# Output weights loaded during the merge, experts' results scaled and added by the scatter, expert rows in pairs

## The edit

Three parts. (1) The first two row blocks of w_out, the router's weights and the second norm's gain are loaded during the merge into SBUF of their own, and the other six blocks of w_out go through the ring of three. (2) `project_out` also stores x2 to DRAM (`sum_rows`). `route` makes, with three bf16 parts of each gate, a gate per slot. `experts` scales its result by that gate and scatters it with an addition onto `sum_rows`, each scatter waiting for the one before. `finish` reads only `sum_rows`, all eight tiles at once, norms in place and stores. (3) The expert weights are laid out so that a partition holds two neighbouring rows: packets of w1 and w3 are 4 KB in place of 2 KB, and w2 is loaded by one DMA per wave. The transposes take every other column to match.

```diff
+class OutFirst:
+    def load(self, sp):
+        for k in range(RING):
+            sp.dma_start(self.raw[:, k, :], self.w_rows[k]).then_inc(self.raw_loaded, DMA)
+        ... w_router (2 DMAs), b_router (2 DMAs) ...
+        sp.dma_start(self.gain_row[:, :], self.gain.to_broadcast([P, D])).then_inc(self.router_loaded, DMA)
 # merge, sync engine
             for s in range(RING):
                 load_gates(s, s)
+            out_first.load(sp)
 # project_out, sync engine
+            for k in range(RING, RING + W_RING):
+                load_w(k)
...
             for s in range(RING):
                 load_x(s, s)
+            for k in range(RING + W_RING, KT):
+                load_w(k)
...
             def store_h2(t, s):
+                sp.wait_ge(added, RING + t + 1)
+                sp.dma_start(sum_tiles[ds(t, 1)].rearrange("a p d -> p (a d)"), row(x2, t)).then_inc(summed, DMA)
 # route, vector engine, ahead of the table's last steps
+            flat_gates = gates[:, :, :].rearrange("p k t -> p (k t)")
+            then(dve.tensor_copy(gate_parts[:, 0, :], flat_gates))
+            then(dve.tensor_tensor(gate_rest[:, 0, :], flat_gates, gate_parts[:, 0, :], ALU.subtract))
+            ... the same for parts 1 and 2 ...
+            for part in range(GATE_PARTS):
+                ins = dve.tensor_tensor(in_block_gate[:, part, :, :], in_block[:, :, :],
+                                        bc(gate_parts[:, part, :], [P, TOPK * TT, BLOCKS], 2), ALU.mult)
+            ins.then_inc(parts_ready, 1)
 # route, tensor engine: 48 matmuls; then ScalarE copies ps to slot_gate
+            for part in range(GATE_PARTS):
+                for j in range(TOPK * TT):
+                    last = pe.matmul(ps[:, 4, 0:BLOCKS], at_slot[:, j, :], in_block_gate[:, part, j, :], ...)
 # expert weights
-        self.w1 = w1.rearrange("e (w k p) f -> e w p k f", k=2, p=P)
-        self.w2 = w2.rearrange("e (w k p) f -> e w k p f", k=2, p=P)
+        self.w1 = w1.rearrange("e (w p k) f -> e w p (k f)", k=2, p=P)
+        self.w2 = w2.rearrange("e (w p k) f -> e w p k f", k=2, p=P)
 # experts
-                pool.indirect_dma_start(out=y_rows, out_offset=bass.IndirectOffsetOnAxis(ap=scatter_dst[:, n:n + 1], axis=0),
-                                        in_=y_out[:, s, :], in_offset=None, bounds_check=TOPK * SEQ - 1, oob_is_err=False).then_inc(scattered[s], DMA)
+                if n > 0:
+                    pool.wait_ge(scattered[1 - s], DMA * ((n + 1) // RING))
+                pool.indirect_dma_start(out=sum_rows, out_offset=bass.IndirectOffsetOnAxis(ap=gather_src[:, n:n + 1], axis=0),
+                                        in_=y_out[:, s, :], in_offset=None, bounds_check=SEQ - 1, oob_is_err=False,
+                                        compute_op=ALU.add).then_inc(scattered[s], DMA)
-                act.activation(y_out[:, n % RING, :], banks(ps, 5, 2), ACT.Copy).then_inc(y_ready, 1)
+                act.activation(y_out[:, n % RING, :], banks(ps, 5, 2), ACT.Copy, scale=slot_gate[:, n:n + 1]).then_inc(y_ready, 1)
-                    last = pe.transpose(ps[:, k // 4, (k % 4) * P:(k % 4 + 1) * P], x_rows[:, s, k * P:(k + 1) * P], c.ident[:, :])
+                    last = pe.transpose(ps[:, k // 4, (k % 4) * P:(k % 4 + 1) * P], x_rows[:, s, every_other(k)], c.ident[:, :])
 # finish, new body
+            for t in range(TT):                      # sync engine
+                load(sp, t)
+            for t in range(TT):
+                sp.wait_ge(scaled, t + 1)
+                sp.dma_start(out_tiles[t], total[:, t, :]).then_inc(stored, DMA)
+            for t in range(TT):                      # scalar engine
+                act.wait_ge(loaded[t], DMA)
+                act.activation(squares[:, :], total[:, t, :], ACT.Square, accum_out=sum_sq[:, t:t + 1]).then_inc(squared, 1)
+                act.wait_ge(squared, t + 1)
+                ...
+                act.activation(root[:, t:t + 1], sum_sq[:, t:t + 1], ACT.Sqrt, bias=eps[:, :], scale=1.0 / D).then_inc(root_done, 1)
+            for t in range(TT):                      # vector engine
+                dve.wait_ge(root_done, t + 1)
+                dve.reciprocal(rstd[:, t:t + 1], root[:, t:t + 1]).then_inc(rstd_done, 1)
+                dve.wait_ge(rstd_done, t + 1)
+                dve.scalar_tensor_tensor(out=total[:, t, :], in0=total[:, t, :], scalar=rstd[:, t:t + 1], in1=gain_row[:, :],
+                                         op0=ALU.mult, op1=ALU.mult).then_inc(scaled, 1)
```

More of the change, by code:

```diff
@@ L75 @@
 UNUSED = 1 << 16
+GATE_PARTS = 3
 Constants = namedtuple("Constants", "ident ident_bf ones tri tri_after tri_before causal_bf")
@@ L1466, in load_first, with __init__, merge @@
             self.load(sp, s, s)
-def merge(nc, c, ps, weights, gates, gated, square_sum, gain, ya_hi, ya_lo, merged):
+class OutFirst:
+    NL = N_GROUPS + NE
+    def __init__(self, nc, ctx, at, w_out, gain, w_group, b_group, w_expert, b_expert):
+        held = Places(nc, at)
+        self.nc = nc
+        self.raw = held.sb("out_first", [P, RING, D])
+        self.gain_row = held.sb("gain2_row", [P, D])
+        self.w_router = held.sb("w_router", [P, KT, self.NL])
+        self.b_router = held.sb("b_router", [P, self.NL])
+        self.w_rows = w_out.rearrange("(k p) c -> k p c", p=P)
+        self.gain, self.w_group, self.b_group, self.w_expert, self.b_expert = gain, w_group, b_group, w_expert, b_expert
+        self.raw_loaded = ctx.enter_context(nc.semaphore("out_first_loaded"))
+        self.router_loaded = ctx.enter_context(nc.semaphore("router_loaded"))
+    def load(self, sp):
+        for k in range(RING):
+            sp.dma_start(self.raw[:, k, :], self.w_rows[k]).then_inc(self.raw_loaded, DMA)
+        with self.nc.allow_non_contiguous_dma(reason="narrow router weights"):
+            sp.dma_start(self.w_router[:, :, 0:N_GROUPS], self.w_group.rearrange("(k p) g -> p k g", p=P)).then_inc(self.router_loaded, DMA)
+            sp.dma_start(self.w_router[:, :, N_GROUPS:], self.w_expert.rearrange("(k p) g -> p k g", p=P)).then_inc(self.router_loaded, DMA)
+            sp.dma_start(self.b_router[:, 0:N_GROUPS], self.b_group.to_broadcast([P, N_GROUPS])).then_inc(self.router_loaded, DMA)
+            sp.dma_start(self.b_router[:, N_GROUPS:], self.b_expert.to_broadcast([P, NE])).then_inc(self.router_loaded, DMA)
+        sp.dma_start(self.gain_row[:, :], self.gain.to_broadcast([P, D])).then_inc(self.router_loaded, DMA)
+def merge(nc, c, ps, weights, out_first, gates, gated, square_sum, gain, ya_hi, ya_lo, merged):
     KA, KW = weights.KA, weights.KW
@@ L1623, in _, with project_out @@
                     dve.tensor_tensor(out, gate[:, s, 0, :], gate[:, s, 1, :], ALU.add).then_inc(added, 1)
-def project_out(nc, c, ps, w_out, x, merged, x2, gain, w_group, b_group, w_expert, b_expert, h2_rows, logits):
+def project_out(nc, c, ps, first, x, merged, x2, h2_rows, sum_rows, logits):
     W_RING = 3
@@ L1645, in project_out @@
         x_tile = sb("x_tile", [P, RING, D])
-        w_router = sb("w_router", [P, KT, NL])
-        b_router = sb("b_router", [P, NL])
-        gain_row = sb("gain2_row", [P, D])
+        w_router, b_router, gain_row = first.w_router, first.b_router, first.gain_row
         sum_sq = sb("sum_sq2", [P, TT])
@@ L1674, in project_out, with raw_row @@
         x_tiles = x[0].rearrange("(t p) d -> t p d", p=P)
-        w_rows = w_out.rearrange("(k p) c -> k p c", p=P)
         h2_tiles = h2_rows.rearrange("(t p) d -> t p d", p=P)
+        sum_tiles = sum_rows.rearrange("(t p) d -> t p d", p=P)
+        summed = sem("x2_stored")
         block = ctx.enter_context(nc.Block())
+        def raw_row(k):
+            return first.raw[:, k, :] if k < RING else w_raw[:, (k - RING) % W_RING, :]
         def tiles(eng, body):
@@ L1700, in _, with load_w @@
         def _(sp):
[L1701 to L1709, removed]
+            def load_w(k):
+                n = k - RING
+                if n >= W_RING:
+                    sp.wait_ge(w_lo_done, k - W_RING + 1)
+                sp.dma_start(w_raw[:, n % W_RING, :], first.w_rows[k]).then_inc(w_loaded[n % W_RING], DMA)
+            for k in range(RING, RING + W_RING):
+                load_w(k)
             for s in range(RING):
@@ L1730, in _ @@
                 sp.wait_ge(stored[s], DMA * (TT // RING) + DMA)
+            sp.wait_ge(summed, DMA * TT)
         @block.scalar
@@ L1753, in body @@
                     turn_out(t - 1)
-            high(0, 0)
             for k in range(KT):
-                act.wait_ge(w_loaded[k % W_RING], DMA * (k // W_RING) + DMA)
-                act.activation(w_hi[:, k, :], w_raw[:, k % W_RING, :], ACT.Copy).then_inc(w_hi_done, 1)
+                n = k - RING
+                if n < 0:
+                    act.wait_ge(first.raw_loaded, DMA * RING)
+                else:
+                    act.wait_ge(w_loaded[n % W_RING], DMA * (n // W_RING) + DMA)
```

(166 more changed lines are left out.)

20 lines of the change are left out of this document (11 added, 9 removed).

## What the kernel has to compute

```python
x = x + hybrid_mixer(rmsnorm(x, norm_mix_g), ...)      # ends in: merged @ w_out
h = rmsnorm(x, norm_ffn_g)
# router: softmax over 4 groups, best group; in it the best 2 of 8 experts
gate = g_w * e_w                                        # one gate per token and choice
for each expert e, on the rows of its tokens:
    out = (silu(xb @ w1[e]) * (xb @ w3[e])) @ w2[e]     # w1, w3: 1024 x 512, w2: 512 x 1024
x = x + sum over the 2 choices of gate * out
return rmsnorm(x, final_g)
```

## The kernel as it stood

| | us |
|---|---|
| median of 3 runs (lowest, highest) | 1923.06 (1921.79, 1924.86) |
| the profiled execution's own time | 1928.23 |
| its span | 1926.4 |
| TensorE busy | 1668.2 (87%) |
| VectorE busy | 1108.5 (58%) |
| ScalarE busy | 866.3 (45%) |
| GpSimd busy | 410.5 (21%) |
| DMA, mean over the span | 160 GB/s, 307.29 MB |

### Profiler output for the unedited kernel

One profiled execution on the slowest core, in us unless ns is written; L12 is line 12 of the kernel. 1 busy time (PEld: TensorE's weight loads), 2 busy tenths in 40 slices (PEclk: granted clock), 3 DMA queues, 4 the chain that ended last, 5 costly groups with the idle time before them and its releaser, 6 DMA issues. The chain is left out here.

```text
span 1926.4 us, 20195 instructions
## 1 busy us (share of the span) xinstructions
PE 1668.2 (87%) x7766; PEld 1337.1 (69%) x7766; DVE 1108.5 (58%) x1038; ACT 866.3 (45%) x928; POOL 410.5 (21%) x235
## 2 busy tenths in 40 slices
PE   6999997889888998677799889649999999999950
PEld 5788886767677786444478668548888888888840
DVE  5100013555555565588653243379998888888836
ACT  5221113545454332222231132147887777777833
POOL 2122124222230421454333100011111111111100
PEclk9999998999989999787799989769999999999985
DMA  4222311000111210110323142369999999999935
GB/s 144 88 96 91 99 55 25 24 20 22 44 45 33 55 44 11 27 29 22 91 87 100 62 145 87 136 219 361 384 388 378 378 375 378 373 374 378 367 127 220
DMA packets 197672, 307.29 MB, mean 160 GB/s; under 512 B 28480, under 2 KB 98112, under 8 KB 197584
## 3 DMA queue, kind: packets, MB, share of 16 engines
q1 hardware_dynamic: 184336, 274.61, 41.1%
q0 software_dynamic: 9216, 16.80, 2.3%
q10 hardware_dynamic: 4032, 14.68, 1.9%
HBM read 285.03 MB, written 37.78 MB: 168 GB/s over the span
## 5 line engine op out<-in xcount | busy, mean ns | idle before, releaser
L2270 DVE TENSOR_TENSOR weights_lo<-weights_raw,weights_hi 128x2048 fp32r<-128x2048 f32 x192 | 436.4, 2291 | 70.2 <-ACT weights_hi L2211 67.4
L2211 ACT ACTIVATE weights_hi<-weights_raw 128x2048 fp32r<-128x2048 f32 x192 | 366.0, 1920 | 132.2 <-DMA weights_raw<-in_w 75.3
L249 PE MATMUL ps<-h_hi,w_hi 128*128 128x512 f32 x768 | 312.8, 407 | 1.2 <-PEq L692 1.2
L249 PE MATMUL ps<-h_lo,w_hi 128*128 128x512 f32 x768 | 307.8, 401 | 0.0
L249 PE MATMUL ps<-h_hi,w_lo 128*128 128x512 f32 x768 | 306.9, 400 | 0.0
L409 POOL TENSOR_TENSOR w_lo<-w_raw,w_hi 128x1024 fp32r<-128x1024 f32 x48 | 117.1, 2440 | 386.0 <-ACT w_hi L405 385.5
L249 PEld LDWEIGHTS ps<-h_hi,w_lo 128*128 128x128 f32 x768 | 146.8, 191 | 36.1
L249 PEld LDWEIGHTS ps<-h_hi,w_hi 128*128 128x128 f32 x768 | 147.4, 192 | 33.6 <-issue 1.3
L249 PEld LDWEIGHTS ps<-h_lo,w_hi 128*128 128x128 f32 x768 | 147.2, 192 | 31.8
L2339 PE MATMUL ps<-weights_hi,x_hi 128*128 128x512 f32 x512 | 161.7, 397 | 0.0
L2339 PE MATMUL ps<-weights_lo,x_hi 128*128 128x512 f32 x512 | 158.9, 392 | 0.0
(11 more groups left out here) (312 smaller groups left out, 2920.8 us busy)
## 6 DMA issues: line engine op xcount, KB each, us to landing
weights_raw<-in_w SPq DMA_DIRECT2D x384, 512.0 KB, 7.0
w_raw<-in_w_in SPq DMA_DIRECT2D x48, 512.0 KB, 3.9
gate<-gate_rows SPq DMA_DIRECT2D x16, 512.0 KB, 4.2
y_tile<-y_rows SPq DMA_DIRECT2D x8, 1024.0 KB, 8.0
gate_rows<-stage ACTq DMA_DIRECT2D x10, 512.0 KB, 2.6
x_all<-in_x SPq DMA_DIRECT2D x8, 512.0 KB, 7.1
silu_z<-stage ACTq DMA_DIRECT2D x8, 512.0 KB, 2.6
z_chunk<-silu_z SPq DMA_DIRECT2D x8, 512.0 KB, 4.1
```

Source lines behind the costliest of these rows:

```text
L249: ins = pe.matmul(out[n], a, b[n], start=opens, stop=closes)
L2211: act.activation(weights.hi[:, s, :, :], weights.raw[:, r, :, :], ACT.Copy).then_inc(w_hi_done[s], 1)
L2270: dve.tensor_tensor(weights.lo[:, s, :, :], weights.raw[:, r, :, :], weights.hi[:, s, :, :].bitcast(F32), ALU.subtract).then_inc(w_lo_done ...
```

## Timing with the edit

The kernel now needs 0.55% less time.

The changed kernel takes 1911.86 us (median of 8 runs, 1907.56 to 1917.9) against 1922.84 us before (8 runs, 1921.16 to 1924.86): ratio 0.9945, 95% interval [0.9931, 0.9959]. That is 11 us less, where 32.5 us less had been forecast, and outside the forecast range of 1876 to 1910 us. The profiled executions span 1911.9 and 1926.4 us, 14.5 us apart, 3.5 us more than the medians.

What follows compares the result with a forecast made beforehand. The prediction took TensorE to bound the experts, the largest stretch, with DMA engines just as full. Its terms, 30 + 6.5 + 2 - 2 - 4 = 32.5 us less, gave 1890 us, range 1876 to 1910.

Steps and rivals of the forecast that it cites:

- The experts: larger packets win, adding scatters take some back, 2 us won: Experts' stage: larger weight packets win part of some 5 us, adding scatters take some back; 2 us won.
- The strongest way to the other side: adding scatters, weights late, 1.5 us per expert: Experts: slow adding scatters on full DMA engines delay weights, costing 48 us, about 1939 us; chance of slower 0.10.
- Larger packets win a part: Experts: larger weight packets may win part of some 5 us that TensorE loses over the late experts.
- The final stage, 30 us less: End of kernel: additions and four-deep ring removed, all eight loads issued at once; 26 us estimated, 30 us less.
- The last scatter, 2 us more: Scatter before the final stage, 8.9 us from issue to GpSimd's release: adding may lengthen it by 2 us.
- routing, 4 us more: Routing: eight more VectorE operations ahead of the gather's indices, costing 4 us.
- The output projection, 6.5 us less: Output projection: earlier loads save 2.5 us on first weight, 3 us on merged_lo, 1 us by earlier full clock.
- The clock: Output projection: an earlier full clock saves 1 us more.

## Review

### Why the prediction was wrong

The forecast was 1890 us; 1911.9 was measured. The main cause is that the experts' scatter with an addition takes twice the DMA engines' time of a plain one, in the stage where those engines are already full. With the addition left out the kernel took 1884.6 us in place of 1911.9, 27 us less, and with the weights in their old layout 1887.9 in place of 1924.8; with two plain scatters in place of the adding one it took 1915.3 us. Some 25 of the 27 us are in the experts' stage (599.0 against 574.3 us), the rest at the end, where the last scatter takes longer.

- *The experts: larger packets win, adding scatters take some back, 2 us won.* This is the step that failed, by the size of one term. The stage took 22.2 us more (576.8 to 599.0 us): in single profiles the addition cost 33.3 us on the old layout of the weights, and the larger packets took back 11.1. The prediction called TensorE the bound, as it was busy in all of a 150 us window, and said in the same paragraph that the DMA engines were just as full (1.03, 383 GB/s) and that an adding scatter reads what it writes; but it gave that read no price and set it off against the packets. With both engines full, what was added to the DMA's work came out as time. A size could have been worked out beforehand: the 2048 result rows are 8.4 MB, and one more pass of them at 383 GB/s is 22 us, an estimate. 24.7 was measured with the new layout. Why it is 33.3 with the old one was not found out. The other stretches together gave 6 us more than forecast; without that luck the miss would have been larger.
- *The strongest way to the other side: adding scatters, weights late, 1.5 us per expert.* The mechanism was the one that acted; 24.7 us over 32 experts is 0.77 us per expert, half of that. It stood as a rival, with 0.10 for a slower kernel, and not as a term of the sum. With the old layout of the weights the addition cost 1.04 us per expert (33.3 / 32), and the kernel, at 1924.8 us, was no faster than before (1923.2 beside it) in spite of all the rest.
- *Larger packets win a part.* Right in kind, and larger than counted where it met the addition: with the pairs undone the kernel took 1924.8 us in place of 1911.9; with the addition left out as well, 1887.9 against 1884.6. The pairs of rows are worth 3 us when the DMA just keeps up, and 13 when it doesn't.
- *The final stage, 30 us less.* 31.5 were measured: 24.7 us from its first load to the end, against 26 estimated. The sum of the bytes was the right one: from 1892 to 1910 us the DMA engines were full, at 417 GB/s where 383 had been counted, and VectorE's last tile was done 6.5 us before the end. The tiles followed each other at 1.4 us, not at the 2 us assumed, and did not set the time.
- *The last scatter, 2 us more; routing, 4 us more.* 2.9 and 3.6 us. In the routing VectorE's eight added operations, from 1248.47 to 1252.12 us, are just that 3.6 us.
- *The output projection, 6.5 us less.* 10.5 us. The starts were sized well: the first product 3.5 us earlier (1109.43 to 1105.92, with 1.3 us of it from before the stage), and the 3.1 us wait for the low part gone. The clock was undersized. By its rows, where two products of 512 columns take 1.05 us at 1.2 GHz and 0.62 at 2.4, TensorE ran at 1.2 GHz from 1109.4 to 1113.0 and, after that 3.1 us of idling, from 1128.0 to 1133.3 us, 8.9 us at half speed; now it does so only from 1105.9 to 1108.7 us. 6.1 us fewer at half speed is worth 3 us, against 1 us forecast. The last 2 us of the 10.5 are not assigned.

The Trainium skill, "DMA: Bandwidth & Descriptors", section "Rules for kernel authors", states that an accumulating DMA reads its destination and writes it later. The runs agree, in that adding costs what a second pass of the rows costs, though the byte counts of the profile don't contain that read: HBM read is 280.84 MB with the addition and without it.

Not tried: whether the addition is cheaper to some other memory or with other row lengths, and a kernel that keeps the plain scatter to separate rows and combines them in the new final stage.

### What to carry to other kernels

Where one window shows two engines full, TensorE at 100% and the DMA at 100%, neither is "the" bound: take whatever a change adds to either as time, and work it out as bytes over the rate in that window. Count a scatter that adds as two passes of its rows. Look for DMA work that can move to a stretch with room: in the changed kernel the DMA share was 0.28 from 1150 to 1220 us, in the output projection, though 1.02 at that stage's start (1104 to 1112 us). No run moved the addition. When a stretch has a chain through one engine and full DMA engines beside it, as the final stage has, read both before naming the bound. When an early gather only turns a wait for rows into a wait for weights, the limit is the shared resource under both, not the order of issue.

### What the runs showed of the hardware

- An indirect scatter with addition has the same packets and bytes in the profile as one without, but the software queue's share of the engines rises from 7.5% to 11.1%, its median landing from 8.7 to 10.4 us, and its issue on GpSimd from 1.38 to 1.95 us.
- The DMA engines of this one core moved 387 GB/s over 150 us in the experts (loads of 0.5 and 1 MB beside gathers and scatters, no addition) and 417 GB/s over 18 us in the final stage (loads and stores of 0.5 MB). The Trainium skill, "DMA: Bandwidth & Descriptors", section "Measured (HBM→SBUF, 128 partitions, SWDGE, issued from GpSimd)", has 425 GB/s for one core alone in transfers of 16 MB. Both stretches here stay below it, with smaller transfers.
- With packets of 4 KB for w1 and w3 and w2 in one load per wave, the weight stream kept 1.00 of the engines busy at 387 GB/s; with 2 KB packets for w1 and w3 and two loads per wave of w2, 1.03 at 383 GB/s (the two kernels without addition, 1350 to 1500 us).
- A transpose that reads every other float32 column has weight loads of 209 ns in place of 144; undoing it saved no time in this kernel (1914.5 us against 1911.9, intervals that overlap).
- TensorE fell to 1.2 GHz after standing idle for 3.1 us behind a stretch in which it had also waited in short pieces, and was back at 2.4 GHz 5.3 us later.
